# Modulation units of a two-block transformer kernel: scaled and halved by GpSimd in the weight ring, summed by TensorE with ones

## The edit

`modulation(i)` does four matmuls instead of eight, with a column of ones as the stationary operand. Before it, GpSimd multiplies each of the unit's eight blocks by its column of silu(c), in the ring, and adds the upper four to the lower four. The units stand at other spots: four in the SSD heads (after every second head), sixteen in the pairs (levels 1 to 4 of each). Some semaphores are merged or dropped.

```diff
-        csil_pad = [tiny[:, o:o + 252].rearrange("p (k c) -> p k c", k=4) for o in (P, T + P)]
+        one_pad = tiny[:, P:P + 63]
...
             def modulation(i):
                 if i == 0:
-                    pe.wait_ge(sem("csil_padded"), 1)
                     open_("mod_all", 0, 7)
-                u = W_MOD_UNIT + i
-                pe.wait_ge(sem(f"weights{u % RING}_loaded"), 16 * (u // RING + 1))
-                w = ring[:, u % RING, :].rearrange("p (k c) -> p k c", k=KT)
-                for r in range(2):
-                    for j in range(4):
-                        k = 2 * j + r
-                        last = mm(PSB[7][32 * j:32 * j + 32, 0:256], csil_pad[k // 4][:, k % 4, 31 - i:63 - i], w[:, k, :],
-                                  i == 0 and r == 0, i == N_MOD1 - 1 and r == 1)
+                pe.wait_ge(sem("mod_scaled"), i + 1)
+                w = ring[:, (W_MOD_UNIT + i) % RING, :].rearrange("p (k c) -> p k c", k=KT)
+                for j in range(4):
+                    last = mm(PSB[7][32 * j:32 * j + 32, 0:256], one_pad[:, 31 - i:63 - i], w[:, j, :],
+                              i == 0, i == N_MOD1 - 1)
                 if i < N_MOD1 - 1:
                     last.then_inc(sem("mod_unit_used"), 1)
...
             cs_row(1)
-            modulation(0)
-            modulation(1)
...
-                modulation(2 + h)
+                if h % 2:
+                    modulation(h // 2)
...
-                    if lv in (2, 4) or (m == 3 and lv in (1, 3)):
-                        modulation(10 + 2 * m + (lv - 1 if m == 3 else lv // 2 - 1))
+                    if lv < 5:
+                        modulation(4 + 4 * m + lv - 1)
...
-            dve.wait_ge(sem("csil_ready"), 1)
-            for half_ in csil_pad:
-                link(V.memset(half_, 0.0))
-            for i, half_ in enumerate(csil_pad):
-                last = V.tensor_copy(half_[:, :, 31:32], csil[:, 4 * i:4 * i + 4].unsqueeze(2))
-            last.then_inc(sem("csil_padded"), 1)
+            link(V.memset(one_pad, 0.0))
+            link(V.memset(one_pad[:, 31:32], 1.0))
...
+            pool.wait_ge(sem("csil_ready"), 1)
+            for i in range(N_MOD1):
+                unit_loaded(unit[0] + i)
+                w = ring[:, (unit[0] + i) % RING, :].rearrange("p (k c) -> p k c", k=KT)
+                for k in range(KT):
+                    last = nc.gpsimd.tensor_scalar(w[:, k, :], w[:, k, :], csil[:, k:k + 1], 1.0, ALU.mult, ALU.mult)
+                ch.link(last)
+                nc.gpsimd.tensor_tensor(w[:, 0:4, :], w[:, 0:4, :], w[:, 4:8, :], ALU.add).then_inc(sem("mod_scaled"), 1)
             unit[0] += N_MOD1
```

More of the change, by code:

```diff
@@ L1474, in _ @@
                 if t == 18:
-                    f(expA[:, :], S("a_log"), ACT.Exp).then_inc(sem("exp_a_ready"), 1)
-                    act.wait_ge(sem("dt_abs_ready"), 1)
+                    f(expA[:, :], S("a_log"), ACT.Exp)
+                    act.wait_ge(sem("dt_step_ready"), 1)
                     f(ym(4, 0, 8), ym(3, 0, 8), ACT.Exp, scale=-1.0).then_inc(sem("dt_exp_ready"), 1)
                 if t == 20:
-                    act.wait_ge(sem("to_end_ready"), 1)
-                    f(ym(3, 0, 8), ym(3, 0, 8), ACT.Exp).then_inc(sem("to_end_exp_ready"), 1)
+                    act.wait_ge(sem("dt_step_ready"), 2)
+                    f(ym(3, 0, 8), ym(3, 0, 8), ACT.Exp).then_inc(sem("dt_exp_ready"), 1)
             act.wait_ge(sem("mixed"), 2)
@@ L1601, in _ @@
                 act.dma_start(slots[b * P:(b + 1) * P, :], A(F_CMB, ROW)).then_inc(sem("slots_emptied"), 16)
-            act.wait_ge(sem("ffn_zeroed"), 1)
             silu_gates(0, "first", 0)
@@ L1917, in _ @@
             link(ts(t3, dt, -1.0))
-            tt(t3, t3, dt, ALU.max).then_inc(sem("dt_abs_ready"), 1)
+            tt(t3, t3, dt, ALU.max).then_inc(sem("dt_step_ready"), 1)
             for i, t in enumerate([WA, GL] + list(range(RR, RR + 12))):
@@ L1931, in _ @@
                     last = four(cs)[:, :, P - 1:P].to_broadcast([8, NT, P])
-                    tt(four(t3), last, four(cs), ALU.subtract).then_inc(sem("to_end_ready"), 1)
+                    tt(four(t3), last, four(cs), ALU.subtract).then_inc(sem("dt_step_ready"), 1)
                 if i == 8:
-                    dve.wait_ge(sem("to_end_exp_ready"), 1)
+                    dve.wait_ge(sem("dt_exp_ready"), 2)
                     tt(de, t3, dt, ALU.mult).then_inc(sem("dt_ready"), 1)
@@ L2207, in add_normed @@
                 n_add[0] += KT - 1
-            V.memset(A(F_UB, 4 * PADW).rearrange("p (t c) -> p t c", t=4)[:, :, 0:3], 0.0).then_inc(sem("ffn_zeroed"), 1)
+            V.memset(A(F_UB, 4 * PADW).rearrange("p (t c) -> p t c", t=4)[:, :, 0:3], 0.0)
             link(V.memset(A(F_ACC, 4096), 0.0))
```

## The computation

```python
c_act = jax.nn.silu(c)                      # [1, 1024]
mod = c_act @ w_mod[l] + b_mod[l]           # w_mod: [1024, 6144]
sh1, sc1, gt1, sh2, sc2, gt2 = [m[:, None, :] for m in jnp.split(mod, 6, axis=-1)]
h = rms_norm(x, g_norm1[l]) * (1.0 + sc1) + sh1
mix = hybrid_mixer(h, ...)
x = (x + gt1 * mix).astype(x.dtype)
```

## The kernel as it stood

| | before |
|---|---|
| median of three runs | 1720.13 us |
| the profiled execution: time / span | 1716.44 / 1714.6 us |
| TensorE, VectorE, ScalarE, GpSimd busy, whole span | 1647.8, 1195.9, 474.9, 684.3 us |
| 184 to 225 us: TensorE, VectorE, GpSimd busy | 35.29, 34.23, 0.00 of 41 us |
| 225 to 260 us: the same | 31.02, 27.89, 0.00 of 35 us |
| 260 to 290 us | 28.80, 20.57, 0.00 of 30 us |
| 290 to 325 us | 32.91, 25.10, 0.00 of 35 us |
| 325 to 357 us | 29.72, 23.62, 0.00 of 32 us |
| share of DMA engines at 184 to 225 us | 0.74 |
| chain of waits at 184 to 360 us | TensorE L458 62.7%, VectorE L1818 16.3% and L1824 2.6%, DMA into the ring 2.7% |
| a 1 MB load into the ring, issue to landing | 4.9 us (median) |

### Profiler output for the unedited kernel

The page is one execution under the profiler, slowest core; times in us unless marked ns, Lnnn a source line. Parts: engine busy times, 40 slices in busy tenths (PEclk is TensorE's granted clock), DMA queues, the critical chain, the costliest instruction groups (busy, mean ns, idle before and its releaser), DMA issues.

```text
span 1714.6 us, 29053 instructions
## 1 busy us (share of the span) xinstructions
PE 1647.8 (96%) x11906; PEld 1286.8 (75%) x11906; DVE 1195.9 (70%) x1609; ACT 474.9 (28%) x724; POOL 684.3 (40%) x382
## 2 busy tenths in 40 slices
PE   8999989999799999999799999999999999999998
PEld 6888577767588888888578787877878767666665
DVE  7959787756688888888674288388546426666674
ACT  4122434522220110111320132221331024544542
POOL 4765000024266666666356535345445640000000
PEclk9999999999899999999899999999999999999999
DMA  6222531131242222222222221213122256888883
GB/s 257 99 98 99 175 122 53 53 125 51 74 185 98 98 98 98 98 98 98 75 99 98 74 68 57 67 57 120 71 74 74 99 208 240 318 338 345 342 327 151
DMA packets 34070, 230.53 MB, mean 134 GB/s; under 512 B 4132, under 2 KB 4388, under 8 KB 8232
## 3 DMA queue, kind: packets, MB, share of 16 engines
q1 hardware_dynamic: 30240, 214.48, 34.4%
q10 hardware_dynamic: 2136, 10.24, 1.5%
q0 software_dynamic: 1584, 4.21, 0.7%
HBM read 220.98 MB, written 9.50 MB: 134 GB/s over the span
## 4 chain that ended last, share of the span: by engine, by line
PE 83%; DVE 8%; DMA 4%; ACT 2%; issue 1%; POOL 1%; SPq 0%; DVEq 0%; POOLq 0%; ACTq 0%
PE psum L458 82%; DVE arena L1818 2%; DMA arena<-units 2%; PE psum L462 1%; ACT arena L1406 1%; DVE arena L1824 1%; DVE in_lo L1818 1%; DMA normed<-units 1%; DVE expert_lo L1818 1%; DVE residual L1818 0%; ACT expert_hi L1406 0%; DVE arena L2502 0%; DMA arena<-x 0%; DVE smalls L2497 0%; DVE tiny L1832 0%
## 5 line engine op out<-in xcount | busy, mean ns | idle before, releaser
L1406 ACT ACTIVATE arena<-psum 128x512 f32<-128x512 f32 (+1 forms) x279 | 143.3, 529 | 751.7 <-PE psum L458 675.9
L458 PE MATMUL psum<-arena 64*64 64x64 f32 (+6 forms) x2852 | 212.5, 258 | 16.4 <-DVE arena L1818 10.0
L458 PEld LDWEIGHTS psum<-arena 64*64 64x64 f32 (+4 forms) x2852 | 142.2, 144 | 72.4 <-issue 48.3
L458 PE MATMUL psum<-normed_hi,w_in_hi 128*128 128x512 f32 x488 | 193.2, 396 | 1.0 <-ACT arena L1406 0.6
L458 PE MATMUL psum<-normed_hi,w_in_lo 128*128 128x512 f32 x488 | 190.4, 390 | 0.0
L458 PE MATMUL psum<-in_lo,w_in_hi 128*128 128x512 f32 x488 | 190.2, 390 | 0.0
L1818 DVE TENSOR_TENSOR arena<-arena,psum 128x512 f32<-128x512 f32 (+2 forms) x200 | 111.6, 588 | 100.5 <-PE psum L458 68.0
L2755 POOL TENSOR_TENSOR w_ff_lo<-weight_ring,w_ff_hi 128x1024 fp32r<-128x1024 f32 x65 | 166.9, 2568 | 5.4
L1824 DVE SCALAR_TENSOR_TENSOR arena<-arena,fixed_data 128x512 f32<-128x512 f32 x138 | 154.8, 1123 | 11.7 <-DVE arena L1821 0.2
L2755 POOL TENSOR_TENSOR w_in_lo<-weight_ring,w_in_hi 128x1024 fp32r<-128x1024 f32 x61 | 154.6, 2534 | 5.1
L2753 POOL TENSOR_SCALAR w_in_hi<-weight_ring 128x1024 fp32r<-128x1024 f32 x61 | 72.2, 1184 | 173.7 <-PE psum L458 157.7
(11 more groups left out here) (299 smaller groups left out, 3590.8 us busy)
## 6 DMA issues: line engine op xcount, KB each, us to landing
weight_ring<-units SPq DMA_DIRECT2D x124, 1024.0 KB, 4.9
arena<-units SPq DMA_DIRECT2D x55, 1024.0 KB, 7.0
normed<-units SPq DMA_DIRECT2D x20, 1024.0 KB, 8.0
slots<-arena ACTq DMA_DIRECT2D x7, 516.0 KB, 9.3
arena<-slots SPq DMA_DIRECT2D x7, 516.0 KB, 5.8
fixed_data<-fixed ACTq DMA_DIRECT2D x1, 2944.0 KB, 10.4
arena<-x SPq DMA_DIRECT2D x4, 512.0 KB, 6.0
arena<-bias_rows ACTq DMA_DIRECT2D x2, 896.0 KB, 4.5
```

Of the source, the lines that this page charges most:

```text
L458: return nc.tensor.matmul(o, l, r, start=start, stop=stop)
L1406: return nc.scalar.activation(o, i, func, **kw)
```

## Measured

Slower: a run takes 2.2% more time than it did.

The kernel after takes 1759.99 us in the median of four runs (1755.62 to 1764.29), against 1719.61 us for four runs of the kernel before: 1.0222 times when all runs are compared, 95% interval 1.0181 to 1.0264 (the two medians alone give 1.0235). It is 40 us slower by the medians, and slower beyond doubt, though the interval leaves open whether by more or less than 2%.

What follows compares the result with a forecast made beforehand. TensorE was taken to bound the kernel at 184 to 357 us, alternating with VectorE and ScalarE. SSD stage -6, pairs -1, added wait +15, contention +12 gave +20 us: 1740 us, range 1720 to 1758.

Steps and rivals of the forecast that it cites:

- Where the wait falls: Unit sums in the pairs: levels 1 and 2 find units ready; third unit 3 us late, fourth over 1 us late.
- How long it is: GpSimd's work per unit in the ring: 5.4 us, scaling in eight pieces 2.8 us; third unit ready 11 us after level 1.
- The 15 us of the sum: Added wait for late third and fourth units in the pairs: about 4 us a pair, 15 us in four.
- Contention: VectorE's 128x512 SBUF operation slows from 688 to 1080 ns beside GpSimd; about 20 us on the chain, adding 12 us.
- The saving: Halved matmul passes and moved units: about 6 us shorter SSD stage, 1 us gained in the pair stage.
- a gain of 6 us in the SSD stage: Ten units become four, 8.5 us less TensorE time beside VectorE; about 6 us of it shortens the stage.

## Afterwards

### Why the kernel is slower, and where the prediction stood

**The main cause.** The forecast was 20 us slower, 1740 us; it is 40 us slower, 1760 us, 2 us above the top of the forecast range. Most of it, about 30 us and 33 at most, comes from TensorE waiting in order for units that GpSimd has not scaled yet, and from the low clock behind these waits. With about the same GpSimd work done aside and awaited by nobody, the kernel took 1726.75 us instead of 1759.99. In the trace 26.1 us are plain waiting. In the first three pairs, which took 141.6 us against 115.8 in that run, 18.8 of the 25.8 us are waits and 6.0 are the same 3090 matmuls lasting longer, at a granted clock of 0.90 against 0.97. Asking for two units of each of three pairs later took away 19.5 us of waits and 21 us of time with GpSimd's work unchanged. Halving the number of scalings took away 12.3 us of waits and 17 us of time, part of it perhaps by less contention. Without GpSimd's part the kernel took 1720.07 us, no different from before. The 33 us are a bound, as the work aside had its addition cut in three, which disturbs VectorE less; in the traces that is worth some 2.6 us (1.6 us in the SSD stage, 1 us in the three pairs), about what one trace each can resolve. The interval of the measured time, 1.0181 to 1.0264 times that of before, leaves each of these sizes open by some 7 us.

**Where the wait falls: right.** The forecast had the first two units of a pair ready, the third and the fourth late, as the levels of a pair, its steps, lie 4 us apart and the ring has two slots. The trace shows sums at 289.03 and 292.82 us without a wait, and waits of 6.1 and 0.9 us ahead of the third and fourth.

**How long it is: the step that failed.** "In eight pieces I estimate 2.8 us, so 5.4 us a unit" was mis-sized. It took the 2.4 us of two wide scalings and added 0.4 us for cutting them in eight. A piece of 128x256 took 456 ns even where VectorE did little (3.65 us for eight, VectorE busy 0.15 of 2.5 us at 303.5 to 306 us) and 650 ns in the mean, so a unit took 6.1 to 7.6 us. The load of the third unit took 6.3 us from the free slot to GpSimd's start, not 5.5. The third unit was ready 14.5 us after level 1, not 11. The 15 us of the sum became 26.1 us of waits, and 30 to 33 us with the clock.

**The clock: left out.** The sum priced each wait at its length. TensorE's granted clock was 1.00 at 289 to 297 us, 0.72 in the wait (0.41 us busy out of 6.5) and 0.50 right behind it, and the unit's matmuls there were recorded with 635 ns instead of 379. Over three pairs that made 6.0 us. TensorE: Matmul & The Clock Gate, in the Trainium skill, says under "What's actually happening" that throttled is the default and activity releases the throttle, with 1.2 and 2.4 GHz as the two speeds; the windows around the wait agree, at 0.50 and 1.00.

**Contention: there, but smaller.** The forecast gave the slowing of VectorE by GpSimd's work 12 us, from 1080 ns against 688 ns of VectorE's commonest operation, 128x512 with two SBUF inputs. In the kernel after that operation took 910 ns, and the run with GpSimd's work aside was only 6.7 us slower than the one without; with the undivided addition it is some 9 us by the traces. In the pairs most of the slower VectorE work lay off the path (115.8 us for three pairs against 114.1 without GpSimd's work); 4.8 us arose up to the end of the SSD stage, where one trace each resolves some 2.5 us. What slowed VectorE most was GpSimd's addition of 128x1024: all ten VectorE instructions above 1.5 us at 184 to 400 us lay beside one. The forecast put contention down to GpSimd's busy time, with no difference between its instructions.

**The saving: smaller and used up.** The forecast counted 7 us gained from fewer matmuls. Halving them gave 6.4 us (1726.42 to 1720.07 us), though a unit fell from 1.07 us to 0.64 and not to 0.53. But moving the units cost 5.8 us (1720.58 to 1726.42 us), where the forecast, for moving and halving together, had a gain of 6 us in the SSD stage. In the trace with the spots moved alone, that stage ended 2.7 us earlier for six units of 1.07 us less, and the three pairs behind it took 6.1 us longer (119.6 us against 113.5). With the units halved as well, the SSD stage ended at 223.44 us, 0.5 us later than before, so no gain is seen there. (These are one trace each, and rough by some 2.5 us.) The matmuls that left it had filled time beside VectorE, and its granted clock was 1.00 before, 0.94 with the spots moved and 0.88 with the units halved as well; how much of the missing gain is the clock's was not tried.

**The errors together.** By the times of the runs, contention was 5 us less than forecast, the gain 6.5 us less, and the waiting with its clock 18 us more (of which some 2.6 us may be contention). That the total was missed by only 20 us owes something to luck, as contention was put too high while the waits were put too low.

### What to carry to other kernels

When a helper engine is put between a load and its user, the ring's turnaround becomes load plus helper, and it is that sum, not the helper's total busy time, that must fit between two uses of a slot; GpSimd idled for 14 us while TensorE was about to wait for it. Price small pieces from a row of that size: 128x256 took 0.46 us where 128x1024 took 1.05. Space the uses by the turnaround: two units of each pair, moved by some 10 us, won back half the loss. Matmuls taken from a stage in which VectorE is busy as long as TensorE (34.2 and 35.3 of 41 us here) may be worth little: six units fewer gave back some 2.7 us of 6.4, and the stage's clock was lower. And look at the helper's longest instruction first, as that is the one that held VectorE up here.

### What the runs showed of the hardware

- GpSimd's scaling took 1.05 us for 128x1024 (its first split of a unit, in the kernel before) and 0.46 to 0.48 us for 128x256, undisturbed: a quarter of the work for 0.45 of the time.
- How much GpSimd holds VectorE up depends on how long GpSimd's single instructions are. An operation of VectorE that takes 0.68 us, 128x512 with two SBUF inputs, took at most 0.93 us in the kernel after beside scalings of 128x256 alone, and up to 2.73 us beside the addition of 128x1024; with the addition cut into pieces of 320 and 384 columns it took at most 1.33 us. Ahead of the SSD stage VectorE kept its 0.68 us beside the small scalings, and GpSimd's piece took 1.15 us; with scalings of 128x1024 and the additions among the same work VectorE fell behind by 7.0 us in 15. SBUF — State Buffer, in the Trainium skill, states under "SBUF: two separate sides" that the port pair the two share is an exclusive lock that the first holder keeps for its whole instruction. In the run with wide scalings one such operation took 2.86 us beside GpSimd's addition, which agrees with it: the addition ran from 165.61 to 168.30 us, VectorE's operation was recorded from 165.99 us and ended at 168.85 us, 0.55 us behind it.
- Making one engine's work shorter (wide scalings, 13.5 us less waiting) left the time at 1763.0 us against 1760. VectorE came 7.0 us later, TensorE waited 6.6 us for it, and its clock behind that wait was 0.50.
